# Gates of four tiles in narrow f32 products, one reference maximum and PSUM sums per 512 carrying tokens, in a fused mLSTM, gMLP and mixture-of-experts layer

**Trace summary.** One profiled execution on the slowest core, in us unless ns is written; L12 is line 12 of the kernel. 1 busy time (PEld: TensorE's weight loads), 2 busy tenths in 40 slices (PEclk: granted clock), 3 DMA queues, 4 the chain that ended last, 5 costly groups with the idle time before them and its releaser, 6 DMA issues. The chain is left out here.

```text
span 2463.1 us, 36932 instructions; the slowest of 8 cores (2360.2 to 2463.1 us)
## 1 busy us (share of the span) xinstructions
PE 1552.5 (63%) x9878; PEld 779.0 (32%) x9878; DVE 1122.0 (46%) x2610; ACT 912.7 (37%) x1562; POOL 788.3 (32%) x1016
## 2 busy tenths in 40 slices
PE   0576767688765768576765504887778878787000
PEld 0343333344432434233333202333333434343000
DVE  1466655677754656566654320222212222222567
ACT  3456564556532545344433201222222222222112
POOL 1111110223231323223133133545444545453325
PEclk9888887899987888888888756989988999999555
DMA  6256665565776686866799429869998686685997
GB/s 162 81 118 139 138 158 122 129 133 134 138 112 69 118 106 110 84 105 96 93 98 135 65 82 278 232 197 236 256 241 223 167 219 165 180 220 174 311 323 302
DMA packets 112534, 397.07 MB, mean 161 GB/s; under 512 B 43756, under 2 KB 44805, under 8 KB 101584
## 3 DMA queue, kind: packets, MB, share of 16 engines
q0 software_dynamic: 59424, 249.49, 48.1%
q1 hardware_dynamic: 43696, 120.06, 17.2%
q10 hardware_dynamic: 9216, 25.17, 6.3%
HBM read 677.16 MB, written 159.42 MB: 340 GB/s over the span
## 5 line engine op out<-in xcount | busy, mean ns | idle before, releaser
L1432 PE MATMUL pf<-wgu,xsT 128*128 128x512 bf16 x760 | 203.6, 416 | 132.1 <-DMA wgu<-wgu_bf,woff_i 67.0
L961 DVE SCALAR_TENSOR_TENSOR cacc<-pre,cw,cacc 128x512 f32<-128x512 f32 x288 | 216.4, 751 | 23.0 <-issue 2.3
L1458 PE MATMUL pf<-wdn,hidT 128*128 128x512 bf16 x760 | 188.6, 393 | 26.1 <-DVE hidT L1572 21.8
L427 PE MATMUL pf<-xT,wqk 128*128 128x512 bf16 x768 | 195.5, 400 | 9.7 <-issue 7.8
L1484 ACT COPY xsT<-ptr 128x1024 bf16<-128x1024 bf16 x95 | 96.2, 1012 | 281.3 <-PE ptr L1421 189.9
L1360 POOL DMA_INDIRECT wdn<-w_dn,woff_i x95 | 94.3, 992 | 305.7 <-PE pf L1458 229.4
L1440 PE MATMUL pf<-wgu,xsT 128*128 128x512 bf16 x760 | 184.8, 387 | 0.0
L353 POOL TENSOR_SCALAR ssh<-ssh 128x1 f32<-128x1 f32 x32 | 7.2, 225 | 528.0 <-ACT junk_h L807 528.0
L1572 DVE COPY hidT<-ptr 128x512 bf16<-128x512 bf16 x95 | 40.2, 424 | 279.9 <-PE ptr L1447 205.3
L579 PE MATMUL pf<-wout,yT 128*128 128x512 bf16 x512 | 141.3, 438 | 41.5 <-ACT yT L786 27.3
L1479 ACT ACTIVATE eg<-pf 128x512 f32<-128x512 f32 x95 | 56.7, 597 | 292.0 <-PE pf L1432 240.6
(11 more groups left out here) (261 smaller groups left out, 3302.2 us busy)
## 6 DMA issues: line engine op xcount, KB each, us to landing
wgu_bf<-w_gu POOLq DMA_DIRECT2D x128, 512.0 KB
yc<-ytok SPq DMA_DIRECT2D x64, 512.0 KB, 18.8
xb<-x_pre SPq DMA_DIRECT2D x32, 512.0 KB, 6.0
xb<-x_main SPq DMA_DIRECT2D x32, 512.0 KB, 4.8
h1b<-x_main SPq DMA_DIRECT2D x32, 512.0 KB
h1buf<-h1b ACTq DMA_DIRECT2D x32, 512.0 KB
...
```

Of the source, the lines that this page charges most:

```text
L427: ins = e.matmul(out=Bq[k % 2][:], lhsT=wqk[:, kc, ch * 128:(ch + 1) * 128], rhs=xT[h % 3][:, kc, :], start=(kc == 0), stop=(kc == 7))
L961: e.scalar_tensor_tensor(out=ca[:], in0=p[:, t:t + 512], scalar=cw[:, t, ch:ch + 1], in1=ca[:], op0=ALU.mult, op1=ALU.add).then_inc(s["con ...
L1432: ins = e.matmul(out=pf[w][:], lhsT=xsT[w][:, kc, :], rhs=wb[:, kc * 1024:kc * 1024 + 512], start=(kc == 0), stop=(kc == 7))
L1458: ins = e.matmul(out=pf[4 + hf][:], lhsT=hidT[t % 2][:, fc * 128:(fc + 1) * 128], rhs=wb[:, fc * 1024 + hf * 512:fc * 1024 + (hf + 1) * 51 ...
```

**Old kernel.**

| | us |
|---|---|
| median of 3 runs | 2415.34 (2412.42 to 2464.39) |
| span of the profiled execution, slowest core | 2463.1 |
| highest of the 3 runs (nearest to that span) | 2464.39 |
| carrying tiles 0 to 31, slowest core, first to last values product | 110.6 to 464.6 |
| main tiles 32 to 63, the same core, to the end of the state | 464.6 to 1394.4 |
| parts B and C, the same core | 1498.3 to 2463.1 |

**Computes.**

```
for each chunk:
  bcum = cumsum(lf);  inter = bcum + m_st
  d[t,s] = bcum[t] - bcum[s] + i[s]            (s <= t)
  m_t = max(inter, max_s d)
  numer = (q k^T * exp(d - m_t)) v + exp(inter - m_t) * C q
  nq = the same sums with 1 for v;  h = numer / max(|nq|, exp(-m_t))
  m_new = max(bcum[-1] + m_st, max_s(bcum[-1] - bcum[s] + i[s]))
  C = exp(bcum[-1] + m_st - m_new) * C + sum_s exp(bcum[-1] - bcum[s] + i[s] - m_new) v k^T
```

**Modification.**

- `gate_sums` takes all four tiles and heads (128x16) as the moving side: one product with the triangle and one with ones; in carrying groups three more with ones, so that the cumulative sum runs over 512 tokens. It no longer waits for `state` and no longer writes Bu. `gate_turned` (j = 2) turns the 128x16 result for the maxima, `gate_max` reduces it, `gate_spread` and `gate_out` come at j = 3. The products of `gates` go to By or Bu instead of Bo.
- In carrying groups one maximum serves 512 tokens. The increments of the four tiles are summed in PSUM, and `state` runs once for the group.
- `ktm` and `ve` have two buffers. `update(T - 1)` stands at the head of tile T on PE (so behind `mix(T - 1)`), `state(T - 1)` at the head on DVE. `values(T)` stands ahead of the wait for `gated` and of all gate products. `project` of the first chunk now waits for `state(T - 1)`.
- On DVE `x2_norm` comes one tile later, `v_norm` ahead of `y_out`, the first `silu_mul` ahead of `weigh`, `residual` ahead of the second `conv`. Keys' chunks come before those of q, and `silu_mul` waits only for the readers of its own half. On ScalarE `y_copy` comes ahead of a tanh and `h_sq` ahead of `x2_copy`. `q_halo` moves from tile 27 to 24. Some constants share buffers, at setup only.

```diff
-GATE = ["gsb", "a_tm", "cum", "tot", "amax"] + ["mst"] * 12 + ["rwd0", "rhs_g", "rhs_d", "gb", "e0", "dn0"]
+GATE_PRE = ["gsb", "a_tm", "tot", "amax", "diag", "gmax", "mx", "dec0", "mst", "e0"]
+GATE_MAIN = ["gsb", "a_tm", "cum", "tot", "amax", "diag", "gmax"] + ["mst"] * 8 + ["dec0", "e0", "dn0", "carry"]
...
+def states(T):
+    return 4 * min(T // 4, NPRE) + 4 * max(0, T - 4 * NPRE)
...
+        ktm = [sa([128, 4, 128], BF16, f"ktm{i}") for i in range(2)]
+        ve = [sa([128, 4, 129], BF16, f"ve{i}") for i in range(2)]
...
+        def gate_bank(h):
+            return By_f if h < NPRE + 2 else Bu
...
-            return list(range(8)) if h >= NPRE else list(range(4, 8))
+            return [4, 5, 6, 7, 0, 1, 2, 3] if h >= NPRE else list(range(4, 8))
...
-                if is_main(T):
-                    e.wait_ge(s["C32"], 4 * T)
+                if is_main(T - 1):
+                    e.wait_ge(s["C32"], states(T))
...
-            def gate_sums(T, h):
+            def gate_sums(h):
                 e.wait_ge(s["spl"], 2 * h + 2)
-                e.wait_ge(s["gate"], gate_step(h, "gsb"))
-                e.wait_ge(s["C32"], 4 * min(T, NTP))
-                e.wait_ge(s["h1"], max(0, 2 * (T - NTP - 1)))
-                e.wait_ge(s["lg"], max(0, T - NTP - 2))
-                for c in range(4):
-                    e.matmul(out=Bo[:, 32 + c * 4:36 + c * 4], lhsT=triu_f[:], rhs=spl[:, c, :], start=True, stop=True)
-                    e.matmul(out=Bo[0:4, 48 + c:49 + c], lhsT=spl[:, c, :], rhs=ones_f[:, 0:1], start=True, stop=True)
-                    e.matmul(out=Bu[0:4, c * 128:(c + 1) * 128], lhsT=gsb[:, c, 0:4], rhs=ident_f[:], start=True, stop=False)
-                    ins = e.matmul(out=Bu[0:4, c * 128:(c + 1) * 128], lhsT=spl[:, c, :], rhs=triu_f[:], start=False, stop=True)
-                ins.then_inc(s["r_pe"], 1)
+                if h:
+                    e.wait_ge(s["gate"], gate_step(h - 1, "gmax"))
+                if h == NPRE - 1:
+                    e.wait_ge(s["q_halo"], 1)
+                lf = spl[:].rearrange("p c h -> p (c h)")
+                e.matmul(out=Bo[:, 32:48], lhsT=triu_f[:], rhs=lf, start=True, stop=(h >= NPRE))
+                if h < NPRE:
+                    for i in range(1, 4):
+                        e.matmul(out=Bo[:, 32 + 4 * i:48], lhsT=ones_f[:], rhs=lf[:, 0:16 - 4 * i], start=False, stop=(i == 3))
+                e.matmul(out=Bo[:, 48:64], lhsT=ones_f[:], rhs=lf, start=True, stop=True).then_inc(s["r_pe"], 1)
+
+            def gate_turned(h):
+                e.wait_ge(s["gate"], gate_step(h, "tot"))
+                e.matmul(out=Bo[0:16, 128:256], lhsT=a_tm[:].rearrange("p c h -> p (c h)"), rhs=ident_f[:], start=True, stop=True).then_inc(s["at_pe"], 1)
 
             def gate_spread(h):
-                e.wait_ge(s["gate"], gate_step(h, "rhs_d"))
-                e.matmul(out=Bo[:, 64:96], lhsT=ones_f[0:4, :], rhs=rhs8[:].rearrange("p c g -> p (c g)"), start=True, stop=True).then_inc(s["gb_pe"], 1)
+                e.wait_ge(s["gate"], gate_step(h, "diag"))
+                e.matmul(out=Bo[:, 64:80], lhsT=ones_f[0:16, :], rhs=diag[:], start=True, stop=True).then_inc(s["gb_pe"], 1)
...
-                    e.wait_ge(s["w"], 2 * m)
-                    e.wait_ge(s["nqa"], 2 * m)
+                    e.wait_ge(s["w"], 2 * m - 1)
+                    e.wait_ge(s["nqa"], 2 * m - 1)
...
-                e.wait_ge(s["C32"], 4 * T)
+                e.wait_ge(s["C32"], states(T))
                 banks = (Bq[0], Bq[1]) if is_main(T) else (Bu, Bv)
+                first, last = is_main(T) or T % 4 == 0, is_main(T) or T % 4 == 3
                 if is_main(T):
                     e.wait_ge(s["q_tap"], chunks_of(T)[-1][0] + 1 if chunks_of(T) else first_chunk(NSUP - 1) + 8)
-                elif T % 4 == 1:
-                    e.wait_ge(s["gate"], gate_step(T // 4 + 1, "amax"))
                 for hp in range(2):
                     for hh in range(2):
                         c = 2 * hp + hh
-                        ins = e.matmul(out=banks[hp][:, hh * 129:(hh + 1) * 129], lhsT=ktm[:, c, :], rhs=ve[:, c, :], start=True, stop=True)
+                        ins = e.matmul(out=banks[hp][:, hh * 129:(hh + 1) * 129], lhsT=ktm[T % 2][:, c, :], rhs=ve[T % 2][:, c, :], start=first and hh == 0, stop=last and hh == 1)
...
+                now = chunks_of(T)
+                if 0 < T <= NTA:
+                    update(T - 1)
                 if T + 9 < NTA:
                     x_transposed(T + 9)
                 if main:
                     gmlp_v(T)
+                if T < NTA:
+                    values(T)
+                if main:
                     e.wait_ge(s["gt"], T - NTP)
                 if T == NTA:
                     e.wait_ge(s["gt"], NT)
+                if g + 1 < NSUP:
+                    if j == 1:
+                        gate_sums(g + 1)
+                    if j == 2:
+                        gate_turned(g + 1)
+                    if j == 3:
+                        gate_spread(g + 1)
+                if j == 3 and g + 2 < NSUP:
+                    gates(g + 2, T)
                 if is_main(T - 3):
                     logits(T - 3)
-                if j == 1 and 1 <= g + 1 < NSUP:
-                    gate_sums(T, g + 1)
-                if j == 2 and 1 <= g + 1 < NSUP:
-                    gate_spread(g + 1)
-                if j == 3 and g + 2 < NSUP:
-                    gates(g + 2)
                 if j == 2 and g - 2 >= NPRE:
                     count(g - 2)
-                if T == NTP - 5:
+                if T == NTP - 8:
                     e.wait_ge(s["wcast"], 8)
                     q_halo()
-                now = chunks_of(T)
-                if T < NTA:
-                    values(T)
                 if now:
                     project(T, *now[0])
                 if T < NTA:
@@ -680,8 +716,6 @@
                     project_out(T)
                 if is_main(T - 2):
                     x2_transposed(T - 2)
-                if T < NTA:
-                    update(T)
                 if main:
                     mix(T)
             count(NSUP - 1)
...
+            def gate_max(h):
+                e.wait_ge(s["at_pe"], h + 1)
+                e.wait_ge(s["gb_pe"], h)
+                e.tensor_reduce(out=amax[:], in_=Bo[0:16, 128:256], axis=AX.X, op=ALU.max).then_inc(s["gate"], 1)
+                e.wait_ge(s["gate"], gate_step(h, "amax"))
+                e.tensor_scalar(out=diag[:], in0=ident_f[0:16, 0:16], scalar1=amax[:, 0:1], scalar2=None, op0=ALU.mult).then_inc(s["gate"], 1)
+
+            def gate_out(h):
+                at = lambda name: e.wait_ge(s["gate"], gate_step(h, name))
+                e.wait_ge(s["gb_pe"], h + 1)
+                e.wait_ge(s["g_exp"], g_exps(h))
+                if h < NPRE:
+                    e.tensor_reduce(out=gm_sb[:, 0, :], in_=Bo[:, 64:80].rearrange("p (c h) -> p h c", c=4), axis=AX.X, op=ALU.max).then_inc(s["gate"], 1)
+                    at("gmax")
+                    e.tensor_tensor(out=mx_sb[:, 0, :], in0=mp_sb[:, 0, :], in1=gm_sb[:, 0, :], op=ALU.max).then_inc(s["gate"], 1)
+                    at("mx")
+                    e.tensor_tensor(out=dec0_tm[:, 0, :], in0=mp_sb[:, 0, :], in1=mx_sb[:, 0, :], op=ALU.subtract).then_inc(s["gate"], 1)
+                    at("dec0")
+                    e.tensor_tensor(out=mp_sb[:, 0, :], in0=mx_sb[:, 0, :], in1=tot_sb[:, 0, :], op=ALU.subtract).then_inc(s["gate"], 1)
+                    e.tensor_tensor(out=e0_tm[:], in0=a_tm[:], in1=mx_sb[:, 0:1, :].broadcast_to([128, 4, 4]), op=ALU.subtract).then_inc(s["gate"], 1)
+                    return
+                e.tensor_copy(out=gm_sb[:], in_=Bo[:, 64:80].rearrange("p (c h) -> p c h", c=4)).then_inc(s["gate"], 1)
+                n = gate_step(h, "gmax")
                 for c in range(4):
                     e.wait_ge(s["gate"], n)
+                    e.tensor_tensor(out=mx_sb[:, c, :], in0=mp_sb[:, c, :], in1=gm_sb[:, c, :], op=ALU.max).then_inc(s["gate"], 1)
+                    e.wait_ge(s["gate"], n + 1)
+                    e.tensor_tensor(out=mp_sb[:, c + 1, :], in0=mx_sb[:, c, :], in1=tot_sb[:, c, :], op=ALU.subtract).then_inc(s["gate"], 1)
+                    n += 2
                 e.wait_ge(s["gate"], n)
...
+                e.tensor_tensor(out=dec0_tm[:], in0=mp_sb[:, 0:4, :], in1=mx_sb[:], op=ALU.subtract).then_inc(s["gate"], 1)
+                e.tensor_tensor(out=e0_tm[:], in0=a_tm[:], in1=mx_sb[:], op=ALU.subtract).then_inc(s["gate"], 1)
+                e.tensor_tensor(out=dn0_tm[:], in0=cum_sb[:], in1=mx_sb[:], op=ALU.subtract).then_inc(s["gate"], 1)
+                e.wait_ge(s["gate"], n + 1)
+                e.tensor_copy(out=mp_sb[:, 0, :], in_=mp_sb[:, 4, :]).then_inc(s["gate"], 1)
...
-                e.wait_ge(s["U_pe"], 2 * T)
-                e.wait_ge(s["g_exp"], 3 * g + 1)
```

(44 more changed lines are left out.)

152 lines of the change are left out of this document (76 added, 76 removed).

**Effect.** The edit saved 5.3% of the run time.

The changed kernel takes 2293.55 us (median of 4 runs, 2262.41 to 2374.32), the kernel before, run again beside it, 2435.5 (4 runs, 2412.42 to 2464.39). The ratio is 0.947, 95% interval 0.936 to 0.959: faster. The profiled execution took 2289.95 us, 174 less than that of before. The prediction was 2287 from a median of 2415.3, and 2336 for the profiled execution.

A forecast was written before the change was run, and what follows sets the result against it. The prediction took hand-offs between engines, none of them full, to set the pace in the first 1394 us. It summed 49 + 25 + 65 + 5 - 16 = 128 us off the 2415.3 median, giving 2287 us, range 2225 to 2375.

The forecast's parts named there:

- Carrying groups, 49 us forecast: Carrying tiles: seven groups gain 7.0 us each from the `state` wait, fewer products and regained clock, 49 in all.
- So five take 2.6 us: `gate_sums` in carrying groups: five narrow f32 products at 0.52 us each replace sixteen that took 6.03.
- Tiles 28 to 32, 25 forecast: Tiles 28 to 32, limited by DVE: 91.2 us falls to 66, a gain of 25 (bounds 10 and 35).
- Main groups, 10.0 forecast: Main tiles: DVE's removed waits less those given back gain 10.0 us a group (2 to 16.6), 65 over tiles 33 to 58.
- only where PE is ahead does it wait, and then DVE isn't waiting for it: Main tiles, `project` waiting for `state(T - 1)`: DVE needs 3.0 us, PE has some 4 of other work; no cost.
- silu part: Main groups: DVE's wait of 5.28 us for `U_pe` in `silu_mul` goes.
- the residual's wait: Main tiles: DVE waits 1.27 us a tile ahead of `residual`, 5.1 a group given back.
- The 6.37 us of DVE's wait for the sums: Main groups: DVE's idle 6.37 us for the gate sums' products goes from its path.
- rival B: Hand-offs close up, PE waiting for ScalarE and DVE instead: gain 30 us, 2 a main group, time 2385; chance 0.08.
- The price of density: Tiles from 42 on: the same bytes in less time cost 16 us of the gain (bounds 0 and 40).
- Rival A: Transfers set the pace from tile 42, so only tiles to 41 gain: 97 us, time 2318; chance 0.17.
- Rival C: Slower: denser gate work and new waits leave PE at 1.2 GHz in main tiles; 2543 if all are slow; chance 0.05.

The follow-up runs named there:

- e7: Changed kernel with the gate sums' narrow products made 16 again (11 extra per carrying group, 14 per main group): 2329.46 us; tiles 0 to 27 took 261.3.
- e8: Changed kernel without the sums in PSUM, DVE adding every carrying tile's product to the state: 2357.54 us; tiles 0 to 27 took 235.7.
- e5: Changed kernel with `state` ahead of `gt_sum` on DVE in main tiles: ratio 0.952 to the kernel before; tiles 36 to 39 took 93.4 us.
- e9: Changed kernel with `state` ahead of `gt_sum`, `y_out` ahead of `v_norm` and `logits` ahead of `x2_norm` on DVE: 2317.05 us; tiles 36 to 39 took 92.6.
- e2: Kernel before with token-id scatters issued two per tile instead of eight every fourth: ratio 0.977 to the kernel before; tiles 42 to 58 took 441.7 us.
- e3: Changed kernel with all 64 token-id scatters behind the last tile of the first part: 2357.65 us; tiles 42 to 58 took 417.4.
- e11: Changed kernel with three weight conversions per carrying tile and one per main tile, instead of one and three: 2548.95 and 2550.83 us.
- e6: Kernel before with key channels projected ahead of query channels and the q/k write no longer waiting for the state's product: 2466.41 us; tiles 36 to 39 took 96.3.

**Why the prediction was right, and which of its steps were not.**

The forecast came in as a number: 128 us were to go from the median, and the ratio of 0.947 on 2415.3 gives 127; the median core of the profiled executions lost 128.4. The mechanism held in the carrying tiles: the wait for `state` and the long block of products are gone, and the groups came to the forecast 34 us. Several terms of the sum were off and cancelled, and that the total fits so closely is luck.

*Carrying groups, 49 us forecast, 50.3 measured.* "So five take 2.6 us" was wrong: they take 1.03. My row of 0.52 us came from a block in which PE ran at half clock, as this stretch of the kernel before, core 1, shows in its last columns but two:

```profile
201.85:207.88 6.03, 6.03 (x33) 3.56 (x33) 0.30 (x1) 0.43 (x2) 1.35 (x3) 0.50 0.97 220
```

The same columns for the five products of the changed kernel, core 3, tile 9:

```profile
178.57:179.60 1.03, 1.03 (x11) 1.03 (x10) 0.68 (x3) 1.03 (x3) 0.00 (x0) 1.00 0.00 0
```

A granted clock of 0.50 is 1.2 GHz. The same kind of product at full clock takes 0.22 (e7). By the rule of the Trainium skill (TensorE: Matmul & The Clock Gate, section LDWEIGHTS) two loads of 128 columns take an estimated 0.21 us; the trace at full clock agrees, and I was wrong to set a row taken at half clock against it. The five products thus gave 1.6 us a group more than forecast, 8.5 by the forecast's other terms. Core 1 gained 9.9 in its group (40.7 to 30.8), but the seven groups gained 7.2 each in the median. Part of what is missing goes with the clock, of which I had counted 1.6 us as regained. It rose only from 0.83 (tiles 0 to 27, core 1 before) to 0.89 (core 3 after), and tile 6, for one, takes 7.1 us on core 1 at a granted clock of 1.00 and 8.7 on core 0 at 0.80. Another part went where an x tile came late (tile 14 of core 3 waits 5.2 us for the keys' copy behind a load 4.6 late). That the PSUM sums would give nothing held (e8); no run took the second buffers away. That the wait for the keys' copy stays held too, at 1.99 us.

*Tiles 28 to 32, 25 forecast, 20 measured.* DVE's work fell to 49.1 (51 forecast), but it stands idle 22 us, not 15. PE waits 9.4 us for the last carrying `state` ahead of the first main tile's v product.

*Main groups, 10.0 forecast, 5.9 measured* in the quiet group. The step that failed is the one on `project` for `state(T - 1)`, "only where PE is ahead does it wait, and then DVE isn't waiting for it". PE waits 1.5 to 2.1 us in each of the tiles 36 to 41 and 0.9 to 2.9 in nine of the seventeen tiles 42 to 58 (core 3), and DVE waits as well, for ScalarE's square, ahead of `gt_sum`; I had counted DVE's 3.0 us without that wait. The silu part held (4.3 measured against 5.28), the residual's wait too (0.94 to 1.03 against 1.27), and `gmlp_u` waits 2.2 for `gate_in` as forecast. The 6.37 us of DVE's wait for the sums went without making tile 37 shorter (21.5 before and after). All terms but the silu part were to give 4.7 a group and gave 1.6 (5.9 - 4.3, if the two add). Taking away the new wait gave back only 1.3 us of a group (e5), the order of e9 2.1. So the deeper error seems to be that I added up the waits of one engine where the others close up behind it: 5.9 lies between the 10.0 of the forecast and the 2 of rival B. (B's own sum takes off 14 us for which the prediction gives no row.)

*The price of density, 16, not seen.* Forecast net for tiles 42 to 58 was 42.5 - 16 = 26.5, measured 27.0. But undisturbed these tiles gained 24 (e2, e3), and what disturbs them cost 56 before and 53 after in these executions. The number was right because two errors cancel. The excess that I scaled was no matter of shorter tiles: without the scatters it is gone (e3), and with fewer conversions it is gone on four cores (e11). Rival A falls as it was put: with every conversion in place and the scatters away, tiles 42 to 58 take 24.6 us at a DMA share of 0.54. What it had right is that transfers make the long tiles.

*Tiles 59 on and the ends.* Tile 59 to the last `state` was to gain 5 and lost 11; with the scatters late it takes 106, so this is a hole as well. The start (-6.5), the way to the first expert product (-16.5) and the rest (-8.1) were costed at nothing, and together they come to 31 us; the stretches that the sum was made of gave 99, not 128. Other executions show how far such stretches vary. The way to the first expert product took 118.2 and 112.0 us in e2 and e6, which have the gates of the kernel before, and 97.9 to 112.9 in the experiments with the changed ones (e3 aside); the rest took 938.1 and 936.2 against 927.2 to 954.4, the start 105.9 and 103.7 against 99.9 to 106.9. So the rest shows no effect of the change, and how much of the other 23 us is its effect stays open.

*The profiled execution.* 2336 was forecast and 2289.95 measured. The slowest core before had lost 50 us more than the median core in tiles 42 to 58 (547.1 against 497.7). I had taken the 128 from the median for that reason, and there it held.

Rival C didn't come: the quiet main group ran at a clock of 0.95. D's 165 wasn't reached.

**What stays open:** why scatters and conversions together slow all cores' transfers for 20 us and more (whether in the DMA queues or in the memory itself), why spread scatters still leave holes (two to four a core in the changed kernel, one in the kernel before), and PE's waits there for nothing that the profile shows (16.3 us ahead of the projections in tile 43 of core 3).
